# A decoder layer with 64 experts: the shared expert's down product moves from pair 0 to pairs 29 and 30, and the residual goes into the sums first

**Profile.** One profiled execution on the slowest core, in us unless ns is written; L12 is line 12 of the kernel. 1 busy time (PEld: TensorE's weight loads), 2 busy tenths in 40 slices (PEclk: granted clock), 3 DMA queues, 4 the chain that ended last, 5 costly groups with the idle time before them and its releaser, 6 DMA issues.

```text
span 991.2 us, 15480 instructions
## 1 busy us (share of the span) xinstructions
PE 972.0 (98%) x6354; PEld 698.5 (70%) x6355; DVE 518.3 (52%) x1051; ACT 394.8 (40%) x709; POOL 52.9 (5%) x54
## 2 busy tenths in 40 slices
PE   8999999999999999999999999999999999999985
PEld 7999999999999999999983444444444444444332
DVE  5988555767679976865675432222223222322224
ACT  6776435656577743455341221122112221222114
POOL 0000202324200000000000000000000000000000
PEclk9999999999999999999999999999999999999998
DMA  8585543333344554656968999999999999999993
GB/s 301 185 305 184 190 149 134 125 127 127 129 175 167 186 196 173 246 212 255 400 242 318 417 421 420 419 419 420 419 420 421 419 420 419 421 420 421 420 419 141
DMA packets 42838, 292.43 MB, mean 295 GB/s; under 512 B 4744, under 2 KB 6928, under 8 KB 8080
## 3 DMA queue, kind: packets, MB, share of 16 engines
q1 hardware_dynamic: 41984, 286.19, 72.7%
q0 software_dynamic: 784, 5.24, 1.4%
HBM read 290.36 MB, written 2.63 MB: 296 GB/s over the span
## 4 chain that ended last, share of the span: by engine, by line
PE 89%; SPq 5%; DMA 3%; DVE 2%; ACT 0%; issue 0%; DVEq 0%; ACTq 0%
PE stream L1627 33%; PE stream L1975 19%; PE stream L1999 10%; PE stream L1652 9%; PE work L1964 5%; SPq L531 5%; DMA place_w<-in_wstream 3%; PE stream L1924 1%; PE stream L1985 1%; PE work L1750 1%; PE stream L1932 1%; PE stream L1926 1%; PE stream L1930 1%; PE work L1726 1%; PE work L1951 1%; PE work L1857 1%
## 5 line engine op out<-in xcount | busy, mean ns | idle before, releaser
L1028 DVE TENSOR_TENSOR w_lo<-raw,w_hi 128x1024 fp32r<-128x1024 f32 x142 | 172.3, 1233 | 55.6 <-ACT w_hi L692 55.4
L1975 PE MATMUL stream<-ring,xg 128*64 128x512 f32 x640 | 197.1, 592 | 3.9 <-DMA place_w<-in_wstream 1.3
L692 ACT ACTIVATE w_hi<-raw 128x1024 fp32r<-128x1024 f32 x142 | 147.1, 1052 | 57.8 <-DMA raw<-in_wdense 39.6
L1627 PE MATMUL stream<-xT_hi,w_hi 128*128 128x256 f32 x560 | 159.4, 285 | 0.0
L1627 PE MATMUL stream<-xT_lo,w_hi 128*128 128x256 f32 x560 | 157.9, 282 | 0.0
L1627 PE MATMUL stream<-xT_hi,w_lo 128*128 128x256 f32 x560 | 157.8, 282 | 0.0
L1975 PEld LDWEIGHTS stream<-ring,xg 128*64 128x64 f32 x640 | 62.8, 137 | 94.5 <-issue 94.5
L1627 PEld LDWEIGHTS stream<-xT_hi,w_hi 128*128 128x128 f32 x560 | 106.1, 190 | 3.7 <-issue 3.1
L1627 PEld LDWEIGHTS stream<-xT_hi,w_lo 128*128 128x128 f32 x560 | 105.9, 189 | 0.0
L1627 PEld LDWEIGHTS stream<-xT_lo,w_hi 128*128 128x128 f32 x560 | 105.6, 189 | 0.0
L1491 DVE TENSOR_TENSOR hh<-h,stream 128x256 f32<-128x256 f32 x32 | 13.5, 421 | 174.1 <-ACT h L954 174.1
(11 more groups left out here) (388 smaller groups left out, 2034.0 us busy)
## 6 DMA issues: line engine op xcount, KB each, us to landing
ring<-in_wstream SPq DMA_DIRECT2D x120, 1024.0 KB, 18.9
raw<-in_wdense SPq DMA_DIRECT2D x73, 1024.0 KB, 4.8
place_e<-in_wstream SPq DMA_DIRECT2D x24, 1024.0 KB, 18.8
place_m<-in_wstream SPq DMA_DIRECT2D x12, 1024.0 KB, 17.1
place_c<-in_wstream SPq DMA_DIRECT2D x12, 1024.0 KB, 18.9
place_w<-in_wstream SPq DMA_DIRECT2D x12, 1024.0 KB, 18.6
place_x<-in_wstream SPq DMA_DIRECT2D x12, 1024.0 KB, 21.1
ln<-in_lnp POOLq DMA_DIRECT2D x3, 1024.0 KB, 7.0
```

What stands on the lines that cost most here:

```text
L692: nc.scalar.activation(w_hi[:, q % ROUNDED, :], raw[:, q % 6, :], ACT.Copy).then_inc(w_rounded, 1)
L1028: tt(w_lo[:, q % 6, :], raw[:, q % 6, :], w_hi[:, q % ROUNDED, :].bitcast(F32), ALU.subtract).then_inc(w_rest, 1)
L1627: last = mm(S[n % 4][:, 0:SEQ], w[:, b, :], a[:, kb, :], start=(kb + j == 0), stop=(kb == chunks * KB - 1 and j == len(parts) - 1))
L1975: last = mm(S[2][e * SLOTS:(e + 1) * SLOTS, :], feature_block(buf, kb)[:, col + e * SLOTS:col + (e + 1) * SLOTS], tiles[e][kb // 4][:, kb ...
```

**Starting point.**

| what | before |
|---|---|
| median of 3 runs | 992.4 us (992.25 to 992.79) |
| the profiled execution's own time | 993.28 us |
| its span in the profile | 991.2 us |
| TensorE busy | 972.0 us (98%) |
| VectorE busy | 518.3 us (52%) |
| ScalarE busy | 394.8 us (40%) |
| HBM read | 290.36 MB |
| mean granted TensorE clock | 0.996 |

**Task.**

```python
gu = t @ w_sh_gu
y = (jax.nn.silu(gu[:, :SHARED_FF]) * gu[:, SHARED_FF:]) @ w_sh_down     # the shared expert
for e in range(N_EXPERTS):
    gu = t @ w_exp_gu[e]
    h = jax.nn.silu(gu[:, :EXPERT_FF]) * gu[:, EXPERT_FF:]
    y = y + gates[:, e:e + 1] * (h @ w_exp_down[e])
...
x = layer_norm(DN_ALPHA * x + moe_ffn(x, ...), ln3_g[l], ln3_b[l])
```

**Patch.** The shared expert's down product leaves pair 0. One token block of it (four 128x512 products) comes behind the down product of pair 29, the other behind that of pair 30, both adding to the open sums. In pair 0 four one-pass products with any operands (`open_sums`) open the banks, and VectorE then overwrites them with the scaled residual instead of adding it. Half of the preparation of the residual (`gain_bias(0)`) moves ahead of a copy of gathered tokens. `wsd` gets another place in SBUF, that of half a token buffer whose last reader is pair 27's gate and up product, and is loaded by the sync queue behind pair 27's refill.

```diff
-        wsd = sb("wsd", [P, 2, D], FR)
+        wsd = sb("wsd", [P, 2, D], 16512 + C_HOT * 4)
...
             for pair in range(refilled):
                 refill(pair, 3 * pair % RING, RING + 3 * pair)
+                if pair == LAST_GROUP - 1:
+                    sp.dma_start(wsd[:], wshd).then_inc(wsd_ld, 16)
             refill(refilled, 3 * refilled % RING, RING + 3 * refilled, tiles=1)
...
-            pool.wait_ge(proj_ready, DONE[-1])
-            pool.dma_start(wsd[:], wshd).then_inc(wsd_ld, 16)
...
                 if pair == PAIRS - 1:
                     nc.scalar.activation(half_var[:, 1:2], ones[:, 0:1], ACT.Sqrt)
-                if pair == 0:
-                    act.wait_ge(shared_mm, 1)
                 act.wait_ge(gate_cp, 2 * (pair + 1))
...
+                if pair == 0:
+                    ve.wait_ge(ln_ld, 32)
+                    gain_bias(0)
                 if pair < LAST_GROUP:
                     ve.wait_ge(gath_mm, KB + 2 * pair + 2)
                     kb = 2 * (pair % 4) + 1
                     leave_gathered(feature_block((pair // 4 + 1) % 2, kb), kb, S[0][:]).then_inc(gath_dve, 1)
                 if pair == 0:
-                    ve.wait_ge(ln_ld, 32)
-                    for t in range(TB):
-                        gain_bias(t)
-                    ve.wait_ge(shared_mm, 1)
+                    gain_bias(1)
+                    ve.wait_ge(sums_open, 1)
                     for t in range(TB):
                         for c in range(2):
                             cols = slice(c * 512, (c + 1) * 512)
                             bank = W[2 * t + c][:]
-                            stt(bank, xres[:, t, cols], ALPHA, bank, ALU.mult, ALU.add).then_inc(residual_done, 1)
+                            ts(bank, xres[:, t, cols], ALPHA, None, ALU.mult).then_inc(residual_done, 1)
...
-            def shared_down():
+            def open_sums():
 
                 pe.wait_ge(hsT_cp, TB + 1)
+                pe.wait_ge(place_done, 2)
+                for bank in W:
+                    last = mm(bank[:], xn_hi[:, 0, 0:P], xn_hi[:, 0, 0:512], start=True, stop=False, skip_group_check=True)
+                last.then_inc(sums_open, 1)
+
+            def shared_down(t):
+
                 pe.wait_ge(wsd_ld, 16)
-                pe.wait_ge(place_done, 2)
-                for t in range(TB):
-                    for c in range(2):
-                        for kb in range(2):
-                            last = mm(W[2 * t + c][:], hsT[:, kb, t * P:(t + 1) * P], wsd[:, kb, c * 512:(c + 1) * 512],
-                                      start=(kb == 0), stop=False, skip_group_check=True)
-                last.then_inc(shared_mm, 1)
+                for c in range(2):
+                    for kb in range(2):
+                        mm(W[2 * t + c][:], hsT[:, kb, t * P:(t + 1) * P], wsd[:, kb, c * 512:(c + 1) * 512],
+                           start=False, stop=False, skip_group_check=True)
...
                 if pair == 0:
                     gather_first()
+                    open_sums()
                 else:
...
                 down(1, places[expert_tile(pair, 2)], down_mm)
-                if pair == 0:
-                    shared_down()
+                if pair >= PAIRS - 3 and pair < PAIRS - 1:
+                    shared_down(pair - (PAIRS - 3))
```

More of the change, by code:

```diff
@@ L402, in layer_kernel @@
         down_mm = sem("down_mm")
-        shared_mm = sem("shared_mm")
+        sums_open = sem("sums_open")
         moe_mm = sem("moe_mm")
```

**Outcome.** Run time went up by 0.91%.

The kernel with the change takes 1002.56 us (median of 6 runs, 1001.36 to 1003.30), the kernel before 993.0 us in the same comparison: a ratio of 1.0091, 95% interval 1.0080 to 1.0103. By the ratio it is slower by 9 us. The profiled execution took 1003.18 us, its span is 1001.1 us instead of 991.2. HBM read is the same, 290.36 MB; TensorE's busy time went from 972.0 to 976.1 us.

The account below looks back on a forecast made before the run. Expert weights set the pace from pair 1 on, and the end follows TensorE: 992.4 + 7.0 (pair 31 later, early gain of 3.4 included) + 0.8 (clock) = 1000.2 us, range 996.0 to 1003.0.

Parts of the forecast that it names:

- wsd's landing at 951.2: Sync queue behind tile 91: wsd, two places behind tile 91's first half, lands near 949.6 + 5.0 - 3.4 = 951.2.
- the wait at 6.3 us: Behind pair 29's down product, ending near 944.9: TensorE stands 6.3 us for wsd, in front of pair 30.
- The way out that the prediction named: wsd lands before 944.9, out of queue order; pair 31 starts at 965.3, time 993.1 us; within 0.2% given 0.08.
- the hole in the DMA around 536 to 542 us: Pair 0: queues run dry behind the shared product; sums opened early bring the weights 3.4 us earlier.
- The two blocks: Halves of the shared product, before and after pair 30, 3.6 us each; pair 31 begins near 971.6 instead of 964.56.
- 0.8 us as a middle way: TensorE's stop for wsd may lower the granted clock: 0.8 us added, an estimate between nothing and some 2 us.
- The forecast's 7.8 us: Whole kernel: pair 31 starting 7.0 us later plus 0.8 us for the clock, added to 992.4 us.

**Why the prediction was right: wsd stood behind other tiles in a full queue, and TensorE stopped for it.**

**Main cause.** In the changed kernel TensorE stood still for 6.45 us behind pair 29's down product, because wsd, the shared expert's down weights, landed only at 951.8. The clock fell in this stop, which made the products behind it 2.2 us slower. With the same products on other data that was already in SBUF, and so without the wait, the kernel took 995.13 us, 1.0014 of the time before, instead of 1.0091. With wsd loaded two places earlier in the same queue, everything else as in the change, it took 995.59 us (1.0021).

**The place in the queue.** The prediction put wsd's landing at 951.2 by counting half tiles of 2.5 us in the sync queue, and the wait at 6.3 us. Measured: 951.8 and 6.45. The half tile ahead of it in the queue had landed by 949.3 and the one behind it landed at 954.3, each worked out from its issue and its time under way. By the Trainium skill, page "DMA: Bandwidth & Descriptors", section "Queues, rings and completion order", each DMA engine takes up descriptors in the order of its ring, though completion as a whole is not promised to be in order; the trace agrees for this load: it landed 27.6 us after it was issued and in its turn. The way out that the prediction named, wsd landing early out of turn, did not come about.

**The gain at the start.** The prediction gave 3.4 us for the hole in the DMA around 536 to 542 us. The hole is gone, and pair 29 starts 2.86 us earlier (934.65 to 931.79). The missing half us lies mostly ahead of the hole: in the changed kernel's profiled execution pair 0 began 0.41 us later (517.44 against 517.03). In the four other kernels with the same early part pair 29 starts 3.5 to 4.8 us earlier than before, so 3.4 was no bad estimate. No run has the early part alone.

**What the gain was spent on.** The move also took wsd's load out of a stretch with room. Before, it was issued at 511.77 and landed 11.0 us later; in the changed kernel, without it, the queues are nearly empty from 518 to 522 us (DMA shares of 0.30 and 0.00, against 0.99 and 0.56). In its new place its megabyte pushes everything behind it back by one place, 2.5 us by the count. With it goes most of the gain: in the kernel without the late products pair 29 starts 3.8 us earlier than before, pair 31 only 0.4 us earlier. Of these 3.4 us the place in the queue is 2.5 and the slow clock there at most 0.4; the rest stays open.

**The products.** The two blocks were priced at 3.6 us each by the old ones in pair 0, and at the full clock they take 3.6 to 3.7 us. They are not a pure loss. Without the products, but with all the loads, the kernel took 992.70 us (0.9989); with them on ready data, 995.13. Of their 7.2 us about 2.4 show. The rest takes the place of lost time that the kernel without them has anyway: behind pair 29's down product it waits 4.8 us for weights, against 1.7 us with the products on ready data, and loses 1.8 us to a slower clock.

**The clock was priced too low.** The prediction added 0.8 us as a middle way between no fall and some 2 us; its rows showed only that the clock fell behind TensorE's end, not what a stop would cost. The clock did fall, to 0.50 between 950 and 956 us, and the first block took 5.89 instead of 3.70 us. With TensorE kept busy on old data through the wait, the clock stayed at 1.00, the block took 3.70 us and the kernel 1000.46 us. This term is 2.2 us. The forecast's 7.8 us lack 2.05 to the trace's 9.85, and of these the clock is 1.4, the smaller gain at the start 0.5 and the wait 0.15. All three lie to the same side, and the result lies near the upper end of the range (996.0 to 1003.0). The page "TensorE: Matmul & The Clock Gate" of the Trainium skill, section "HAM oscillation — how this bites in real kernels", tells of the same mechanism, waits for loads that bring the clock down so that the products behind run slow; the rows agree, with 1222 ns for the slowest of the sixteen matmuls of the late products against their median of 592 ns.

**What it adds up to.** To the start of pair 31: 2.87 us earlier at pair 29's end, then 6.45 of wait, 5.82 and 3.63 of products, less 3.05 us of waits for weights that are no longer needed and 0.13 in pair 30: 9.85 us. The measured ratio of 1.0091 is 9.0 us.

**What to carry to other kernels.**

Work moved into slack needs its operands there too: before moving a product late, count the transfers that stand ahead of its load in the queue, and compare the landing with the moment at which the engine gets there in program order. TensorE took up its products in program order, so one late megabyte became a stop in front of work whose data was ready: pair 30's first weights had landed by 947.2, and its first product came at 957.7. Here two places in the queue were worth 7 us. Price such a stop with the clock that follows it, not with its length alone.

**What the runs showed of the hardware.**

Some stops cost more than their own time, others did not, and the clock's fall can come after the stop. Stops of 1.3 us before the gate and up products of the last pairs in the kernel before, of 1.69 us in the run on other data, and of 2.18 us in the run with wsd earlier left the granted clock at 1.00. A stop of 3.49 us in the run without the products was followed by a lower clock that began only when TensorE was at work again: the down product behind it took 5.35 instead of 3.58 us, 1.8 us more. After the stop of 6.45 us the loss was 2.2 us, hardly more than after the one of half its length. Each is one traced execution, and no run changed the length of a stop alone.
